# Two-body look-ahead in forgetting attention, and a reordered start of the first projection

**Profiler page.** The page is one execution under the profiler, slowest core; times in us unless marked ns, Lnnn a source line. Parts: engine busy times, 40 slices in busy tenths (PEclk is TensorE's granted clock), DMA queues, the critical chain, the costliest instruction groups (busy, mean ns, idle before and its releaser), DMA issues.

```text
span 1728.5 us, 20576 instructions
## 1 busy us (share of the span) xinstructions
PE 1647.5 (95%) x8070; PEld 1323.0 (77%) x8070; DVE 825.4 (48%) x1268; ACT 676.1 (39%) x1204; POOL 61.1 (4%) x112
## 2 busy tenths in 40 slices
PE   5999999999896979999999999999999999999997
PEld 5787676676784558788888888888888888888886
DVE  5315534666766455543344245555424455555332
ACT  5214217567432454353432134444324344443221
POOL 2000210000101300000000000000000000000000
PEclk8999899999898999999999999999999999999998
DMA  5121000000201136000021033333122434332222
GB/s 149 49 50 37 25 13 25 25 14 13 73 25 61 62 113 234 6 25 1 1 80 49 5 106 98 98 98 98 67 98 92 122 98 122 97 98 92 97 96 95
DMA packets 166920, 121.31 MB, mean 70 GB/s; under 512 B 23448, under 2 KB 140456, under 8 KB 166824
## 3 DMA queue, kind: packets, MB, share of 16 engines
q1 hardware_dynamic: 165496, 115.53, 21.9%
q10 hardware_dynamic: 1328, 4.46, 0.7%
HBM read 115.77 MB, written 4.19 MB: 69 GB/s over the span
## 4 chain that ended last, share of the span: by engine, by line
PE 61%; DVE 1%; ACT 0%; DMA 0%; issue 0%; DVEq 0%
PE tail_b L100 19%; PE tail_b L102 19%; PE tail_b L101 19%; PE tail_b L2287 2%; PE tail_b L2262 1%; PE tail_b L2251 0%; PE tail_b L2274 0%; PE tail_b L2199 0%; DVE tail_wl L1963 0%; PE tail_b L2322 0%; PE tail_b L2406 0%; DMA tail_wr<-in_w_out 0%; DVE tail_xs L1998 0%; ACT tail_xs L1798 0%; DVE XR L2126 0%
## 5 line engine op out<-in xcount | busy, mean ns | idle before, releaser
L2119 DVE TENSOR_TENSOR ff_wl<-ff_wr,ff_wh 128x512 fp32r<-128x512 f32 (+1 forms) x176 | 168.5, 958 | 329.9 <-ACT ff_wh L1906 329.9
L1906 ACT ACTIVATE ff_wh<-ff_wr 128x512 fp32r<-128x512 f32 (+1 forms) x176 | 148.7, 846 | 377.9 <-PE tail_b L102 377.9
L102 PE MATMUL tail_b<-HH,ff_wl 128*128 128x512 f32 x704 | 274.1, 389 | 0.0
L101 PE MATMUL tail_b<-HL,ff_wh 128*128 128x512 f32 x704 | 274.0, 389 | 0.0
L100 PE MATMUL tail_b<-HH,ff_wh 128*128 128x512 f32 x704 | 274.0, 389 | 0.0
L100 PE MATMUL mix_gb<-HH,mix_wh 128*128 128x512 f32 x432 | 183.8, 425 | 9.4 <-DVE mix_wl L828 4.0
L101 PE MATMUL mix_gb<-HL,mix_wh 128*128 128x512 f32 x432 | 170.9, 395 | 0.0
L102 PE MATMUL mix_gb<-HH,mix_wl 128*128 128x512 f32 x432 | 170.6, 395 | 0.0
L100 PE MATMUL tail_b<-tail_wh,HH 128*128 128x512 f32 x384 | 154.3, 402 | 7.0 <-DVE tail_wl L1963 5.8
L102 PEld LDWEIGHTS tail_b<-HH,ff_wl 128*128 128x128 f32 x704 | 132.2, 188 | 27.6
L101 PEld LDWEIGHTS tail_b<-HL,ff_wh 128*128 128x128 f32 x704 | 132.2, 188 | 27.3
(11 more groups left out here) (344 smaller groups left out, 2473.0 us busy)
## 6 DMA issues: line engine op xcount, KB each, us to landing
ff_wr<-in_ffn_w_up SPq DMA_DIRECT2D x88, 512.0 KB, 3.6
ff_wr<-in_ffn_w_down SPq DMA_DIRECT2D x88, 256.0 KB, 2.7
mix_wr<-in_w_in SPq DMA_DIRECT2D x26, 512.0 KB, 3.5
mix_wr<-in_xa_wkv SPq DMA_DIRECT2D x16, 512.0 KB, 3.5
XR<-in_x SPq DMA_DIRECT2D x8, 512.0 KB, 6.2
tail_wr<-in_w_out SPq DMA_DIRECT2D x16, 256.0 KB, 5.6
XR<-in_x ACTq DMA_DIRECT2D x1, 4096.0 KB, 18.8
tail_wr<-in_xa_wq SPq DMA_DIRECT2D x16, 256.0 KB, 4.4
```

The lines of the kernel that those rows point to most:

```text
L101: pe.matmul(out, hi_w, lo_x, start=False, stop=False)
L102: return pe.matmul(out, lo_w, hi_x, start=False, stop=last)
L1906: act.activation(part(FWH[m % FPART], m), part(FWR[m % FRAW], m), ACT.Copy).then_inc(w_hi, 1)
L2119: dve.tensor_tensor(part(FWL[m % FPART], m), part(FWR[m % FRAW], m), part(FWH[m % FPART], m), ALU.subtract)\
```

**Old kernel.**

- time, median of 3: 1734.88 us (1730.87 to 1735.4)
- profiled execution: time / span: 1730.29 us / 1728.5 us
- TensorE matmul busy: 1647.5 us (95%)
- TensorE weight load busy: 1323.0 us (77%)
- VectorE busy: 825.4 us (48%)
- ScalarE busy: 676.1 us (39%)
- granted TensorE clock, mean: 0.981

**Reference program.**

```python
h = rms_norm(x, ln_mix[l])
(fq, fk, fv, ff, sz, ...) = split_columns(h @ w_in[l], IN_SPLITS)
y_fox = forgetting_attention(fq, fk, fv, ff + fox_f_bias[l], ...)
...
# forgetting_attention, for each of 8 blocks of 128 queries, 4 heads of width 64
logits = einsum('bqhd,bkhd->bhqk', q[:, start:end], k[:, :end]) * scale
logits = logits + cum_log_f[:, :, start:end, None] - cum_log_f[:, :, None, :end]
probs = softmax(where(causal, logits, MASK_VALUE), axis=-1)
outs.append(einsum('bhqk,bkhd->bqhd', probs, v[:, :end]))
```

**Modification.** In the attention loop the scores, logits, maxima and exponentials of body u + 2, in place of u + 1, are made in body u, with two bodies made ahead of the loop. TensorE makes the first chunk of those scores behind the transposes of body u and the second behind the fill-in steps, ahead of the outputs. VectorE takes the reciprocals of the sums ahead of the previous body's output and then does logits and maxima without a break. ScalarE loads the table for logarithm and exponential ahead of the loop.

At the start, the first 16 steps go in fours between and behind the last three x transposes; before, eight steps stood ahead of two transposes and eight ahead of the third. ScalarE's and VectorE's work on halves 3 and 4 (copies out, and the next weight's split) moves from behind the small-row chain to within it.

```diff
 # ScalarE, start
             act.activation(MX[0:64, 6, :], MX[0:64, 6, :], ACT.Ln, bias=one[0:64, :]).then_inc(E("sm_ln"), 1)
+            halves(3, 5)
             act.wait_ge(E("sm_te"), 1)
...
-            halves(3, 2 * F0)
+            halves(5, 2 * F0)
 # ScalarE, FoX
+            act.preload_act_table_set(LN_EXP)
             for entry in CUM(0):
                 extra(entry)
             fox_exp(0)
+            fox_exp(1)
...
-                if u + 1 < len(PAIRS):
-                    fox_exp(u + 1)
+                if u + 2 < len(PAIRS):
+                    fox_exp(u + 2)
 # VectorE, start
             dve.tensor_tensor(chunks(t2, P), ends(x, P), chunks(x, P), ALU.subtract).then_inc(E("sm_te"), 1)
+            halves(3, 5)
             dve.wait_ge(E("sm_we"), 1)
...
-            halves(3, 2 * F0)
+            halves(5, 2 * F0)
 # VectorE, FoX
-            logits(0)
-            maxima(0)
+            for u in range(2):
+                logits(u)
+                maxima(u)
             late = range(0)
             for u in range(len(PAIRS)):
+                inverse_sums(u)
                 if u:
                     fox_out(u - 1)
-                if u + 1 < len(PAIRS):
-                    logits(u + 1)
-                inverse_sums(u)
-                if u + 1 < len(PAIRS):
-                    maxima(u + 1)
+                if u + 2 < len(PAIRS):
+                    logits(u + 2)
+                    maxima(u + 2)
 # TensorE, start
             pe.wait_ge(E("x_lo"), NT)
-            halves(0, 1)
-            x_transposes(NT // 2 + 1)
-            x_transposes(NT // 2 + 2)
-            halves(1, 2)
-            x_transposes(NT // 2 + 3)
+            for j in range(3):
+                fill(4 * j, 4 * j + 4)
+                x_transposes(NT // 2 + 1 + j)
+            fill(12, 16)
             pe.wait_ge(E("x_lo"), 2 * NT)
             halves(2, 2 * F0)
 # TensorE, FoX
             scores(0, 0)
+            scores(1, 0)
             for u, (hp, i) in enumerate(PAIRS):
-                new = u + 1 < len(PAIRS)
-                if new:
-                    scores(u + 1, 0)
                 if u == 0:
                     fill(*FOX_A[u])
                 transposes(u, 0)
-                if new and PAIRS[u + 1][1] >= 4:
-                    scores(u + 1, 1)
                 if u:
                     fill(*FOX_A[u])
                 if i >= 4:
                     transposes(u, 1)
+                if u + 2 < len(PAIRS):
+                    scores(u + 2, 0)
                 for entry in FOX_AT(u):
                     extra(entry)
                 fill(*FOX_B[u])
+                if u + 2 < len(PAIRS) and PAIRS[u + 2][1] >= 4:
+                    scores(u + 2, 1)
                 outputs(u)
```

**Forecast.** TensorE was taken to bound the kernel at the start and in the attention loop. The start's 3.8 + 1.6 + 1.8 = 7.2 us and no net loop gain summed to about 7 us: 1728 us, range 1720 to 1735.

**Outcome.** The kernel now needs 0.94% more time.

The kernel with the change takes 1750.93 us (median of 4, 1747.4 to 1751.22) beside 1732.88 us for the kernel before on the same chip (median of 4): ratio 1.0094, 95% interval 1.008 to 1.0109. It is slower by 18 us. The profiled executions have spans of 1749.0 and 1728.5 us.

What follows compares the result with a forecast made beforehand.

Steps and rivals of the forecast that it cites:

- 3.8 us wait for a bank: At the start: TensorE's 3.8 us wait for ScalarE's copy out of a bank goes, with halves 3 and 4 moved earlier.
- 1.6 us wait for the last low parts of x: At the start: TensorE's 1.6 us wait should go, since four steps now stand behind the last x transpose.
- 1.8 us of lower clock: At the start: the clock of 0.94 where the longer wait ends, 6% of 30 us, should mostly come back.
- 7.2 us: Whole gain forecast at the start: 3.8 + 1.6 + 1.8 us from two waits and the clock.
- the loop at no net gain: Attention loop: little left to win, some new waits expected on ScalarE's probability copies, net gain set at none.
- the 1.2 us for exponentials: Attention loop: TensorE's waits for exponentials, 1.2 us in all, should go with two bodies ahead.
- the 1.3 us for a score bank at the loop's head: Attention loop's head: TensorE's 1.3 us wait for a score bank should stay.
- the rival: Long loop bodies: busy ScalarE delays probability copies, TensorE falls to 84%, some 15 us lost, about 1742 us; slower: 0.10.

**Why the prediction was wrong.**

**The main cause, outright.** In the attention loop ScalarE's program has the exponentials of body u + 2 ahead of the copies of body u + 1's transposed probabilities, and the scores that these exponentials need are made late in body u, just ahead of its outputs. ScalarE stood 43.7 us waiting for the maxima from them while the copies, which could have run, lay behind; TensorE, which needs the copied bank back for its next transposes, waited 15.3 us, eight times in six of the long bodies, where it had waited 0.7 us. Its granted clock over the loop fell too, from 1.00 to 0.94. The loop went from 111.9 to 134.7 us and the kernel from 1732.88 to 1750.93 us. With only ScalarE's exponentials put back to one body ahead, the kernel took 1719.95 us and the wait was gone; with only the scores moved earlier it took 1729.12 us and the wait was 1.2 us. Either half of the cause, taken away, brings the kernel below its time before; in the second case the loop still took 115.9 us.

**Right: the start.** The prediction said that a 3.8 us wait for a bank and a 1.6 us wait for the last low parts of x would go, and that 1.8 us of lower clock would come back: 7.2 us. Both waits went, the clock from 60 to 90 us rose from 0.94 to 1.00, and TensorE reached the transposes of the small rows 7.4 us earlier. The start alone took 1727.58 us beside 1733.04.

**Too large: what of it arrives.** The prediction carried all of the 7.2 us to the end. In the trace of the start alone 7.4 us had become 3.4 us by the attention loop, with the same listed waits on the way and the clock lower in two stretches by 3.6 us together; by the medians 5.5 us arrived. So a term for the clock taken from one stretch need not be kept: with the same listed waits at other times, the clock was lower elsewhere. Of the traces of four kernels with the new start, from 120 to 140 us three show 0.91 and one 1.00, and from 240 to 260 us all show 0.91, where the one trace of the kernel before shows 1.00 in both. The clock itself was not varied, so why it fell there is not shown.

**Wrong: the loop at no net gain.** This is the step that failed. The prediction saw that ScalarE would have to finish body u + 2's exponentials ahead of body u + 1's copies, and that the scores came late, and then gave the new waits no number. They cost 22.8 us: 13.4 us of added idle time of TensorE, and 9.4 us of added busy time for the same work, nearly all of it (an estimate of 8.6 us) from the lower clock. The chain can be laid in a row. In the stretch from 334 to 342 us after the change: end of the scores 334.99, logits, two maxima, two exponentials to 339.87, a weight's high part, first copy at 340.82, TensorE goes on at 341.54: 6.55 us, all serial but for small overlaps. TensorE had for it the outputs, one group of transposes and two fill-in steps, which ended at 338.86 (341.54 - 2.68): 3.87 us. The difference is the wait. Of the loop's small terms, the 1.2 us for exponentials went as forecast; the 1.3 us for a score bank at the loop's head, which the prediction kept, fell to 0.4 us.

**Wrong reason in the rival.** The prediction's way to the other side had the right place (probability copies held up in the long bodies) and came to 1742 us, 9 us short; its own shares, 97% falling to 84% over 112 us, give 17 us rather than its 15. It took ScalarE to be short of capacity, since it had been busy 25.25 us of 30 late in the loop. But ScalarE became less busy: 64.8 us of the loop's 134.7, where it had been 73.4 of 111.9. What holds is order, not load. The Trainium skill, "PSUM — Partial Sum Buffer", section "Engine vs sequencer instructions", says that the queues of ScalarE and VectorE are strict first-in, first-out; by that rule the copies cannot pass the waiting exponentials, and the trace agrees: body 5's first copy starts at 340.82 us, behind body 6's exponentials, though its transposes had begun at 336.37.

**Small: the table loads.** ScalarE has nine loads fewer, and its busy time fell by 9 us; in a loop where ScalarE was waiting, no gain shows. The one load placed ahead of the loop lasts 1283 ns and stands ahead of the first copy of the running sums; TensorE's wait there rose from 0.5 to 1.9 us. The loads were not tried alone. The Trainium skill, "ScalarE: Activation LUTs", section "What ACT_TABLE_LOAD costs", states the same 1283 ns for the load.

**What to carry to other kernels.**

Look-ahead can be set for each engine by itself: on an engine with a program in fixed order, put the far-ahead work behind what the next body needs, or keep it one body ahead while the engines that feed it run two ahead. Here scores, logits and maxima two ahead with exponentials one ahead took 1719.95 us, and everything two ahead 1750.93. Count the buffers too: with two sets of score buffers and the scores made earlier, VectorE waited 16.9 us for a set to be read. Before moving work ahead of a copy that frees a bank, add up the chain that this work waits for and compare it with what the bottleneck engine has to do meanwhile; a busy share does not tell this.

**What the runs showed of the hardware.**

In this loop TensorE's added idle time of 13.4 us came with a granted clock of 0.94 in place of 1.00 and, for the same work, 9.4 us more of busy time. After the change, behind a wait of 2.15 us that ends at 352.4 us, the granted clock was 0.53 from 354 to 356.3 us. At this lower level of 1.2 GHz the fill-in matmuls of 512 columns start 0.42 to 0.43 us apart:

```profile
354.47 0.63 PE L102 MATMUL mix_gb<-HH,mix_wl 128*128 128x512 f32 x1
354.89 0.63 PE L100 MATMUL mix_gb<-HH,mix_wh 128*128 128x512 f32 x1
355.32 0.63 PE L101 MATMUL mix_gb<-HL,mix_wh 128*128 128x512 f32 x1
```

At 344 us, with a granted clock of 1.00 (2.4 GHz), they started 0.23 us apart. The Trainium skill, "TensorE: Matmul & The Clock Gate", section "Wait — 56ns, not 53.3ns?", gives 426.7 ns and 215.7 ns from start to start for 512 columns at the two levels. The slow one agrees; the fast one is a little shorter than measured here, and for this kernel the 0.23 us count.
